# Modulation rows of layer 1's second norm accumulated on GpSimd in layer 0's feed-forward

**Profiler page.** How to read it: one execution, slowest core, us unless ns; L and a number is a source line. 1 busy time by engine, 2 the same in 40 slices (tenths; PEclk the granted TensorE clock), 3 DMA queues, 4 the chain that set the end, 5 groups by cost and what they waited for, 6 DMA issues and landing times.

```text
span 1023.6 us, 15786 instructions
## 1 busy us (share of the span) xinstructions
PE 992.7 (97%) x6264; PEld 913.7 (89%) x6264; DVE 729.3 (71%) x1243; ACT 449.3 (44%) x730; POOL 102.0 (10%) x99
## 2 busy tenths in 40 slices
PE   8999999999999999999999999999999999999995
PEld 4798894789999999999999889567999999999995
DVE  5697878878888879657678887896888555553333
ACT  3466556455333333343335665544643333333321
POOL 0003333003000000000001332300200000000100
PEclk9999999999999999999999999999999999999998
DMA  9842246225554555354442234541544333323331
GB/s 383 353 182 97 89 160 233 106 84 219 187 207 162 201 203 187 107 186 169 159 166 84 72 123 166 172 166 42 206 165 164 124 124 123 123 85 119 136 113 62
DMA packets 30681, 158.79 MB, mean 155 GB/s; under 512 B 3424, under 2 KB 4384, under 8 KB 20128
## 3 DMA queue, kind: packets, MB, share of 16 engines
q1 hardware_dynamic: 28896, 145.96, 39.4%
q10 hardware_dynamic: 1728, 12.06, 2.8%
HBM read 155.48 MB, written 2.52 MB: 154 GB/s over the span
## 4 chain that ended last, share of the span: by engine, by line
PE 86%; DVE 6%; ACT 3%; DMA 3%; issue 1%; POOL 0%; SPq 0%; DVEq 0%; POOLq 0%; ACTq 0%
PE ps L518 25%; PE ps L520 25%; PE ps L519 25%; DMA adas<-wada_dram 3%; DVE wlo L1412 1%; PE ps L547 1%; PE ps L605 1%; ACT whi L1088 1%; PE ps L981 1%; PE ps L960 1%; PE ps L779 1%; PE ps L859 1%; PE ps L969 0%; PE ps L564 0%; PE ps L806 0%
## 5 line engine op out<-in xcount | busy, mean ns | idle before, releaser
L518 PE MATMUL ps<-h_hi,whi 128*128 128x386 f32 (+1 forms) x1104 | 379.3, 344 | 3.2 <-DVE wlo L1412 2.1
L520 PE MATMUL ps<-h_hi,wlo 128*128 128x386 f32 (+1 forms) x1104 | 374.8, 339 | 0.0
L519 PE MATMUL ps<-h_lo,whi 128*128 128x386 f32 (+1 forms) x1104 | 373.3, 338 | 0.0
L1412 DVE TENSOR_TENSOR wlo<-stage,whi 128x2048 fp32r<-128x2048 f32 (+2 forms) x106 | 219.5, 2071 | 104.0 <-ACT whi L1088 103.0
L1088 ACT ACTIVATE whi<-stage 128x2048 fp32r<-128x2048 f32 (+2 forms) x106 | 184.3, 1738 | 210.4 <-PE ps L520 210.1
L518 PEld LDWEIGHTS ps<-h_hi,whi 128*128 128x128 f32 x1104 | 208.5, 189 | 10.3 <-issue 8.6
L519 PEld LDWEIGHTS ps<-h_lo,whi 128*128 128x128 f32 x1104 | 208.7, 189 | 0.3
L520 PEld LDWEIGHTS ps<-h_hi,wlo 128*128 128x128 f32 x1104 | 207.5, 188 | 0.0
L518 PE MATMUL ps<-hid_hi,whi 128*128 128x384 f32 x352 | 118.4, 336 | 0.0
L520 PE MATMUL ps<-hid_hi,wlo 128*128 128x384 f32 x352 | 118.3, 336 | 0.0
L519 PE MATMUL ps<-hid_lo,whi 128*128 128x384 f32 x352 | 118.3, 336 | 0.0
(11 more groups left out here) (304 smaller groups left out, 1157.0 us busy)
## 6 DMA issues: line engine op xcount, KB each, us to landing
stage<-wf_dram SPq DMA_DIRECT2D x44, 1024.0 KB, 4.8
adas<-wada_dram SPq DMA_DIRECT2D x80, 512.0 KB, 5.8
stage<-wf_dram SPq DMA_DIRECT2D x32, 704.0 KB, 4.1
stage<-win_dram SPq DMA_DIRECT2D x18, 1024.0 KB, 4.8
stage<-wout_dram SPq DMA_DIRECT2D x8, 1024.0 KB, 6.0
adaf<-wada_dram ACTq DMA_DIRECT2D x6, 1024.0 KB, 15.3
small<-small_dram SPq DMA_DIRECT2D x2, 1202.5 KB, 10.5
stage<-win_dram ACTq DMA_DIRECT2D x2, 1024.0 KB, 13.5
```

The costliest lines, as they stand in the source:

```text
L518: mm(out, ah, bh, start=(k == 0), stop=False)
L519: mm(out, ah, bl, start=False, stop=False)
L520: return mm(out, al, bh, start=False, stop=(k == n - 1))
L1412: tt(wlo[:, g % 2, 0:width], stage[:, g % 2, 0:width], whi[:, g % 2, 0:width].bitcast(F32), ALU.subtract)\
```

**Starting point.**

- median of 3 runs: 1026.93 us (1025.69 to 1027.23)
- span of the profiled execution: 1023.6 us
- TensorE busy: 992.7 us (97%)
- VectorE busy: 729.3 us (71%)
- ScalarE busy: 449.3 us (44%)
- GpSimd busy: 102.0 us (10%)
- TensorE on the chain that ended last: 86%
- VectorE on that chain: 6%
- loads of `w_ada` blocks on that chain: 3%

**Task.**

```python
def _modulation(cond, w_ada, b_ada):
    m = jax.nn.silu(cond) @ w_ada + b_ada          # (1024,) @ (1024, 6*1024)
    return jnp.split(m[:, None, :], 6, axis=-1)

def _layer(x, cond, lp, ctx, rope):
    sh1, sc1, g1, sh2, sc2, g2 = _modulation(cond, lp['w_ada'], lp['b_ada'])
    h = _rmsnorm(x, lp['norm1_w']) * (1 + sc1) + sh1
    u = h @ lp['w_in']
    ...
    mix = jnp.concatenate([y_ssd, y_ret, y_mla], axis=-1)      # Mamba-2, retention, latent attention
    x = x + g1 * (mix @ lp['w_out'])
    h2 = _rmsnorm(x, lp['norm2_w']) * (1 + sc2) + sh2
    a, gt = jnp.split(h2 @ lp['ffn_w1'], 2, axis=-1)           # 1024 x 5632
    x = x + g2 * ((jax.nn.silu(a) * gt) @ lp['ffn_w2'])        # 2816 x 1024
    return x, ...
```

**Patch.** GpSimd takes over the blocks of p = 9 and p = 10 (sh2 and sc2 of layer 1), during layer 0's feed-forward: for each of 16 blocks and each of two conditions it multiplies the block by a condition column into `pool_part` and adds that to `pool_acc`. The first block of each vector is multiplied straight into `pool_acc`. TensorE sums `pool_acc` over the partitions: p = 9 together with p = 6 beside the up projection, and p = 10 by itself after four of the eight tiles of the down projection. TensorE's 16 `ada_block` calls in layer 1's attention stretch, and the transposes and additions behind them, go. The blocks come in through the memory of `small`, two buffers, on SyncE's queue among the weight loads, so layer 1's `small` is loaded later. The accumulator lies in `upad`, so the zeroing of `upad`, and with it GpSimd's sums of squares, come after the last sum of `pool_acc`.

```diff
+POOLED = (9, 10)
+POOL_WITH = {6: 9}
+POOL_TILES = [(p, k) for p in POOLED for k in range(KD)]
+POOL_UP = {6: 2, 7: 3, 8: 4, 9: 5, 10: 6, 11: 7, 12: 8, 13: 9, 19: 10, 20: 11, 21: 12}
+POOL_DOWN = {0: 13, 1: 14, 2: 15}
...
+        pool_part = sb("pool_part", [P, BLK // 2])
+        pool_rows = small[:, 0:BLK].rearrange("p (b n) -> p b n", b=2)
+        pool_acc = upad[:].rearrange("p a t -> p (a t)")[:, 0:BLK].rearrange("p (s n) -> p s n", s=2)
...
+            def load_pool(n):
+
+                p, k = POOL_TILES[n]
+                if n >= 2:
+                    sp.wait_ge(pool_used, n - 1)
+                sp.dma_start(pool_rows[:, n % 2, :], wada_d[(POOLED[0] - 2) * KD + 2 * k + p - POOLED[0]])\
+                    .then_inc(pool_in[n % 2], 16)
...
                 for i in range(2):
                     load_w(L, N_WIN + i, wout_d[L * N_WOUT + i])
-                for k in range(KD):
-                    load_ada(L * 6 + 3, k, 2)
+                if L == 0:
+                    for k in range(KD):
+                        load_ada(L * 6 + 3, k, 2)
...
                 if L + 1 < DEPTH:
-                    sp.dma_start(small[:], small_d[L + 1]).then_inc(small_in, 16)
+                    for n in range(2):
+                        load_pool(n)
                 for h in range(2, N_F1):
                     load_w(L, FFN + h % 2, wf1_d[L * N_F1 + h], BLK, h // 2, 2)
                     for p, k in beside[h - 2]:
                         if (p, k) not in first:
                             load_ada(p, k)
+                    if L + 1 < DEPTH:
+                        if h in POOL_UP:
+                            load_pool(POOL_UP[h])
...
                     if L + 1 < DEPTH:
                         load_ada(8, i)
+                        if i in POOL_DOWN:
+                            load_pool(POOL_DOWN[i])
+                        if i == 4:
+                            sp.wait_ge(pool_used, len(POOL_TILES))
+                            sp.dma_start(small[:], small_d[L + 1]).then_inc(small_in, 16)
...
                 last.then_inc(acc_ps, 1)
+                if p in POOL_WITH:
+                    sum_pooled(POOL_WITH[p], 256)
+
+            def sum_pooled(p, c0):
+
+                pe.wait_ge(pool_step, 4 * KD * (POOLED.index(p) + 1))
+                for s in range(2):
+                    for j in range(4):
+                        last = mm(ps[j * CW:(j + 1) * CW, 4, c0:c0 + 256], pick[:, s, :],
+                                  pool_acc[:, s, j * 256:(j + 1) * 256], start=(s == 0), stop=(s == 1))
+                last.then_inc(pool_ps, 1)
...
-                ada_block(L * 6 + 3, 0, 2)
-                ada_block(L * 6 + 3, 1, 2)
+                def ada_pair(k):
+                    if L == 0:
+                        ada_block(L * 6 + 3, k, 2)
+
+                ada_pair(0)
+                ada_pair(1)
...
-                with pe.Fori(1, KD // 2) as i:
+                if L + 1 < DEPTH:
+                    ffn_down(1, 0)
+                    ffn_down(1, 1)
+                    pe.wait_ge(ada_out, TURN[10])
+                    sum_pooled(10, 0)
+                    ffn_down(2, 0)
+                    turn_beside(TURN[10], 1)
+                    ffn_down(2, 1)
+                with pe.Fori(3 if L + 1 < DEPTH else 1, KD // 2) as i:
...
                 if L + 1 < DEPTH:
 
                     pool.wait_ge(w_used, L * NB + FFN + 2)
+                    for n, (p, k) in enumerate(POOL_TILES):
+                        pool.wait_ge(pool_in[n % 2], 16 * (n // 2 + 1))
+                        for s in range(2):
+                            done = 4 * n + 2 * s
+                            if n == KD and s == 0:
+                                pool.wait_ge(pool_ps, 1)
+                            if k == 0:
+                                g.tensor_scalar(pool_acc[:, s, :], pool_rows[:, n % 2, :], cond[:, k, s:s + 1], None, ALU.mult)\
+                                    .then_inc(pool_step, 2)
+                            else:
+                                if done:
+                                    pool.wait_ge(pool_step, done)
+                                g.tensor_scalar(pool_part[:], pool_rows[:, n % 2, :], cond[:, k, s:s + 1], None, ALU.mult)\
+                                    .then_inc(pool_step, 1)
+                                pool.wait_ge(pool_step, done + 1)
+                                g.tensor_tensor(pool_acc[:, s, :], pool_acc[:, s, :], pool_part[:], ALU.add).then_inc(pool_step, 1)
+                        pool.wait_ge(pool_step, 4 * n + 4)
+                        pool.sem_inc(pool_used, 1)
+                    pool.wait_ge(pool_ps, len(POOLED))
                     g.memset(upad[:], 0.0).then_inc(pads_zeroed, 1)
                 for k in range(1, KD - 1):
                     pool.wait_ge(sq_ready, L * 16 + KD + k + 1)
```

More of the change, by code:

```diff
@@ L59 @@
 PART_TILES = 8
-TURNS = 5
 CW = 32
@@ L80, with ring, parts_of @@
 SUMMED = (5, 6, 7, 8, 11)
+POOLED = (9, 10)
[3 more added lines that the diff above has]
+POOL_DOWN = {0: 13, 1: 14, 2: 15}
+def ring(p):
+    return p if p < POOLED[0] else p - len(POOLED)
+TURN = {2: 1, 3: 2, 5: 3, 6: 4, 7: 5, 10: 6, 8: 7, 11: 8}
+def parts_of(p):
+    return (p, POOL_WITH[p]) if p in POOL_WITH else (p,)
 def last_tile(L, p):
@@ L162, in program @@
         ada_used = sem("ada_used")
+        pool_in = [sem(f"pool_in{m}") for m in range(2)]
+        pool_step = sem("pool_step")
+        pool_used = sem("pool_used")
+        pool_ps = sem("pool_ps")
         ada_out = sem("ada_out")
@@ L429, in load_ada @@
                     b = k * w + half
-                    sp.wait_ge(ada_used, p * KD + b + 1)
+                    sp.wait_ge(ada_used, ring(p) * KD + b + 1)
                     sp.dma_start(adas[:, b % 4, :], wada_d[(p - 2) * KD + b]).then_inc(ada_in[b % 4], 16)
+            def load_pool(n):
[4 more added lines that the diff above has]
+                    .then_inc(pool_in[n % 2], 16)
             def load_w(L, n, src, width=BLK, i=0, per=0):
@@ L544, in ada_block @@
                     b = k * w + half
-                    pe.wait_ge(ada_in[b % 4], p * 32 + 16 * (b // 4) - 48)
+                    pe.wait_ge(ada_in[b % 4], ring(p) * 32 + 16 * (b // 4) - 48)
                     for j in range(4):
@@ L558, in sum_rows @@
             def sum_rows(p, turn):
-                pe.wait_ge(ada_used, p * KD + KD + 4)
+                pe.wait_ge(ada_used, ring(p) * KD + KD + 4)
                 pe.wait_ge(ada_out, turn)
@@ L681, in _ @@
                             sum_squares(L * 12, ny[:, 1, :], L * 16, nv[:, 1, :])
-                    pe.wait_ge(mod_ready, L * TURNS + 2)
+                    pe.wait_ge(mod_ready, TURN[L * 6 + 1] + 2)
                     w_ready(L, 1)
@@ L688, in _ @@
                 if L:
-                    sum_rows(L * 6 + 2, L * TURNS + 1)
+                    sum_rows(L * 6 + 2, TURN[L * 6 + 2])
                 else:
@@ L740, in _ @@
                 pe.wait_ge(tr_ready, L * 4 + 3)
-                ada_turn(L * TURNS + 1, bank=7)
+                ada_turn(TURN[L * 6 + 2], bank=7)
                 pe.wait_ge(tr_ready, L * 4 + 4)
@@ L762, in _ @@
                 pe.wait_ge(sel_ready, 1)
-                pe.wait_ge(mod_ready, L * TURNS + 3)
+                pe.wait_ge(mod_ready, TURN[L * 6 + 2] + 2)
                 for c in range(NCH):
@@ L877, in _ @@
                 query(3)
-                ada_block(L * 6 + 3, 2, 2)
+                ada_pair(2)
                 pe.wait_ge(gsq_ready, L * 4 + 3)
@@ L883, in _ @@
                 last.then_inc(parts_ps, 1)
-                ada_block(L * 6 + 3, 3, 2)
+                ada_pair(3)
                 pe.wait_ge(ret_state, L * 4 + 4)
@@ L894, in _ @@
                 mm(ps[:, 7, 0:T], ones, sq_c[:, 0, :], start=True, stop=True).then_inc(ms_ready, 1)
-                ada_block(L * 6 + 3, 4, 2)
+                ada_pair(4)
                 ret_values(1)
                 ret_scores(2)
-                ada_block(L * 6 + 3, 5, 2)
+                ada_pair(5)
                 ret_values(2)
@@ L905, in _ @@
                     mm(ps[:, 2 + hp, 0:512], small[:, c0:c0 + 128], ck[:, 0:512], start=True, stop=True).then_inc(k_ps, 1)
-                ada_block(L * 6 + 3, 6, 2)
+                ada_pair(6)
                 pe.wait_ge(ry_taken, L + 1)
@@ L919, in _ @@
                         .then_inc(vm_ps, 1)
-                ada_block(L * 6 + 3, 7, 2)
+                ada_pair(7)
                 pe.wait_ge(q_ready, L * 2 + 2)
@@ L952, in _ @@
                 for i in range(NATT + 3):
-                    if i == 1:
-                        ada_turn(L * TURNS + 2, 2)
+                    if i == 1 and L == 0:
+                        ada_turn(TURN[3], 2)
                     if i < NATT:
@@ L988, in _ @@
                             pe.wait_ge(mix_ready, L * KD + KW2)
-                        if m == 1:
-                            pe.wait_ge(mod_ready, L * TURNS + 4)
```

(51 more changed lines are left out.)

**Outcome.** Slower: a run takes 4.5% more time than it did.

The changed kernel takes 1073.12 us (median of 5 runs, 1068.89 to 1074.95) beside 1027.23 us for the kernel before on the same chip: a ratio of 1.0448, with a 95% interval from 1.0435 to 1.0462. It is 46 us slower. The two profiled executions are 49.5 us apart (spans of 1073.1 and 1023.6 us).

What follows compares the result with a forecast made beforehand. TensorE was taken to bound layer 0's up projection, with VectorE's weight splits having little to spare. 80 + 10 + 5 - 12 gave 83 us, shaded to 73: 1100 us, between 1045 and 1130.

Steps and rivals of the forecast that it cites:

- main term: Layer 0's up projection: TensorE waits about 80 us for split weights, as GpSimd's 114 us there delay VectorE.
- cost in the down projection: Layer 0's down projection: the last three GpSimd tiles beside it cost 10 us more.
- give-back: Layer 1's attention stretch: products and row waits leaving TensorE return 15 us at most, 12 likely.
- squares: Layer 0's down projection: ScalarE's squares wait for GpSimd's sums, which now follow all its tiles, costing 5 us.
- The turns: VectorE operations with two SBUF operands seem to alternate with GpSimd's, one instruction at a time: 3.24 us against 2.47 alone.
- A rival that falls: From the follow-up runs, not the prediction: block loads among the weight loads delay the weights; no chance given.

**Why the prediction was right in direction and range, and where its terms were off.**

**The main cause.** The kernel became 46 us slower (1073.12 against 1027.23 us) because GpSimd's operations on SBUF, its additions above all, and VectorE's with two SBUF operands take turns, and in layer 0's up projection VectorE had only 31.5 of 180 us to spare. With 56 of GpSimd's 60 operations cut from 1024 to 32 columns, and all loads, waits and sums on TensorE kept, the kernel took 1037.0 us. With GpSimd's sums of squares also moved ahead of its wait for TensorE's last sum it took 1027.19 us, the time of before. These two edits account for the loss to within some 2 us: 34.6 us are the length of GpSimd's operations (1061.81 to 1027.19 us, squares first in both), 11.3 us the order (1073.12 to 1061.81 us).

**The range held partly by luck.** The prediction added 73 us, the kernel 46. Its main term was 46 us too high and the cost in the down projection 6 us; against that stood a give-back of 12 us that hardly came, and squares that cost about twice the 5 us allowed for them. It took 10 us off because GpSimd's multiplies might be shorter than it had them; they were longer, and what was smaller is the time for which they hold VectorE up.

**The turns.** The prediction read them from one pair of VectorE accumulations that took 3.24 us where GpSimd's 1.17 us addition fell into it, and 2.47 us without. That held: VectorE needed 65 us more for the same 1243 instructions. The Trainium skill, page "SBUF — State Buffer", section "Who interferes with whom", says that a VectorE instruction with two SBUF inputs contends with a GpSimd instruction that reads SBUF, and that one with at most one SBUF input outside the two-port modes does not. The traces agree: VectorE's scaling from PSUM, with one SBUF operand, kept its 0.95 us throughout.

**The size of that term: 80 us forecast, 34 us measured in the up projection.** The prediction put GpSimd's time at 8.8 us for each of 13 blocks, took all of those 114 us from VectorE, let 33 of them go into VectorE's free time, and had TensorE wait for the rest. Thirteen blocks did fall there. The step that was mis-sized is that all of GpSimd's time is taken from VectorE: VectorE was busy for 53 us more (201.53 against 148.41 us), of which 19 went into its idle time (32.2 us before, 13.1 after). GpSimd's own time was underrated: a multiply takes 2.85 us alone and an addition 2.39, not 2.1 and 2.6, and with waiting they come to 196 us in all, not 140. But a multiply takes little from VectorE, 0.78 us at its start where the trace shows one beside a pair of VectorE's operations, while an addition can take its whole 2.4 us. With the additions narrowed to 32 columns and the multiplies whole, VectorE was busy for 12.4 us more than with both narrow and the kernel took 1028.06 us; with the multiplies narrowed and the additions whole it was busy for 40.7 us more and the kernel took 1047.62 us. The Trainium skill, page "SBUF — State Buffer", section "SBUF: two separate sides", has the shared pair of ports held for the whole instruction; for the multiply with a column of scalars these traces show otherwise, and the measurement decides. The path was also wider than forecast: of the 25.6 us for which TensorE stood still in the up projection only 12.0 went to split weights, and 13.6 to VectorE's own accumulation blocks, which TensorE sums.

**The squares: 5 us forecast, 11.3 measured** (9.8 with GpSimd's operations narrow). The mechanism was right: GpSimd's sums of squares stood behind TensorE's last sum, ScalarE's square waited 12.26 us for them and held back the next weight split, and TensorE stood for 6.7 us. What was left out is that TensorE's granted clock fell in that stop. Stretches of the changed kernel (busy us and instructions of PE, PEld, DVE, ACT, POOL; granted clock, DMA share, GB/s):

```profile
520.00:525.00 5.00, 1.47 (x5) 1.50 (x6) 3.24 (x3) 2.99 (x3) 0.99 (x1) 0.50 0.13 24
525.00:530.00 5.00, 5.00 (x26) 5.00 (x25) 4.46 (x7) 1.21 (x3) 1.16 (x1) 0.83 0.92 354
...
700.00:730.00 30.00, 24.22 (x120) 15.32 (x121) 24.89 (x42) 17.95 (x34) 5.62 (x7) 0.77 0.22 74
```

From 520 to 525 us it is 0.50, the 1.2 GHz level, and the products that start again at 523.5 us come every 0.32 us instead of every 0.17 to 0.18.

**The down projection: 10 us forecast for its last three blocks, 4 measured.** It is 13.7 us longer in all, and with the squares first 5.3 us, of which 1.5 us remain when GpSimd's operations are narrow as well. So some 4 us belong to GpSimd's blocks.

**The give-back: 12 us forecast, 1.3 measured once the costs are taken away, none in the changed kernel.** The prediction took the products and load waits that leave TensorE (8.98 and 6.9 us) and struck off only 4 us for VectorE's work close behind. The step that failed is that they were counted as if TensorE set the end of layer 1's attention stretch. Without them, and with GpSimd's operations narrow and the squares first, the kernel took 1027.19 us beside 1026.43 us; its trace still shows 3.6 us more in layer 0's feed-forward, so the stretch itself got 1.3 us shorter. In the 17 us before the attention scores VectorE is busy for 14.56 us with the products and 15.30 without. The chain that ended last had shown TensorE's products and their loads there, because they were the last of several things that TensorE waited for; without them that chain runs through VectorE's work from 662.5 to 680.4 us. In the changed kernel even that 1.3 us is lost: the granted clock averages 0.77 from 700 to 730 us (the last line above), where TensorE was busy for 24.22 us, beside 1.00 and 27.98 us in the 30 us of the same work before. That the clock ate it is read from the trace alone and was not tried by a run.

**A rival that falls.** The blocks' loads share SyncE's queue with the weights, and SyncE waited 60 us for GpSimd. With these loads left out the kernel still took 1071.76 us; in the changed kernel ScalarE waited for a weight load only 1.3 us in the whole feed-forward.

**What to carry to other kernels.**

Work moved to an idle GpSimd is paid by VectorE where both use SBUF: count GpSimd's operations on two tensors at up to their full length (here 40.7 of 72 us were taken) against VectorE's idle time in that stretch, and see which of VectorE's own operations they hold up. Time taken off TensorE is worth what the next engine leaves: look at VectorE's busy share in that stretch before counting on it. When an engine gets a long new piece of work, look at what stands behind it in its program order; here a small sum for which ScalarE waited 12 us cost 10 to 11 of the 46 us.

**What the runs showed of the hardware that was not expected.**

- A GpSimd multiply of 128x1024 by a column of scalars took 2.85 us, longer than an addition of two tensors (2.39 us), yet held a pair of VectorE's operations up by only 0.78 us.
- It is held up whole itself: behind a VectorE split of 2.28 us it showed 5.65 us.
- Not only VectorE's operations with two SBUF operands were held up. Its multiply of a block by a column, which reads one SBUF tensor, took 2.78 us beside GpSimd's addition (the two lines below, from the kernel after) and 0.74 us in the kernel before; why this one was held no run here shows.
- TensorE's granted clock fell to 0.66 on average from 310 to 320 us, where TensorE was busy for 5.34 of 10 us, and was back at 1.00 in the next 10 us.

```profile
252.04 2.39 POOL L2124 TENSOR_TENSOR upad<-upad,pool_part 128x1024 f32<-128x1024 f32 x1
252.21 2.78 DVE L1512 TENSOR_SCALAR acc<-adas,cond 128x1024 f32<-128x1024 f32 x1
```
